# Moving half of the sample's query projections from the prompt's attention stage into the first MLP block

## What was changed

The query projections with m = 4 to 7 (12 of the 24) leave section B. In section C they take the place of the eight empty steps: eight stand one by one between the first eight hidden steps of the prompt's MLP, four behind them. The prompt's attention in section B is merged at 0.7 main steps for each key step in place of 1.05, as there are fewer main steps, and the eight modulation pieces begin at main step 1, 2.8 steps apart, in place of step 20 and 1.5 apart. The late rotations have a scratch buffer of their own, and the sample's attention scores wait only for the query half that they read.

```diff
-    main += [("rk", t, m) ...] + [("rq", t, m) for h in range(2) for t in range(3) for m in range(4 * h, 4 * h + 4)]
-    adas = [(20 + 1.5 * i, ("ada", 0, 2 + i // 2, i % 2)) for i in range(8)]
-    o += [("sec", "B")] + merge(main, attn(0, 1, 1.05), adas)
+    main += [("rk", t, m) ...] + [("rq", t, m) for t in range(3) for m in range(4)]
+    adas = [(1 + 2.8 * i, ("ada", 0, 2 + i // 2, i % 2)) for i in range(8)]
+    o += [("sec", "B")] + merge(main, attn(0, 1, 0.7), adas)
...
-    main = linear(0, "wo") + [("v", 1, b) for b in range(2, 10)] + b0[0][:8] + [("idle",)] * 8 + b0[0][8:] + b0[1] + b0[2]
+    main = linear(0, "wo") + [("v", 1, b) for b in range(2, 10)]
+    late = [("rq", t, m) for t in range(3) for m in range(4, 8)]
+    main += [x for i in range(8) for x in (b0[0][i], late[i])] + late[8:] + b0[0][8:] + b0[1] + b0[2]
...
+    RT = [..., [view(X0 + 64000, [352], F32), view(X0 + 54336, [352], F32)]]
...
+    ROPE_BUF = {x: 0 if x[1] == "halo" else n % 2 + (2 if x[0] == "rq" and x[2] >= 4 else 0) for n, x in enumerate(ROPES)}
+    ROPE_BUF = {x: {3: 1}.get(i, i) for x, i in ROPE_BUF.items()}
...
-                    q.wait_ge(rope_set, ("rq", 2, 7))
+                    q.wait_ge(rope_set, ("rq", 2, 4 * jp + 3))
...
-                            q.wait_ge(rope_set, ROPES[-1])
+                            q.wait_ge(rope_set, ("rq", 2, 3))
```

More of the change, by code:

```diff
@@ L248, in schedule @@
     main = [("rk", "halo", m) for m in range(2)] + [("v", 1, b) for b in (0, 1, 10, 11)]
-    main += [("rk", t, m) for t in range(3) for m in range(2)] + [("rq", t, m) for h in range(2) for t in range(3) for m in range(4 * h, 4 * h + 4)]
-    adas = [(20 + 1.5 * i, ("ada", 0, 2 + i // 2, i % 2)) for i in range(8)]
-    o += [("sec", "B")] + merge(main, attn(0, 1, 1.05), adas)
+    main += [("rk", t, m) for t in range(3) for m in range(2)] + [("rq", t, m) for t in range(3) for m in range(4)]
+    adas = [(1 + 2.8 * i, ("ada", 0, 2 + i // 2, i % 2)) for i in range(8)]
+    o += [("sec", "B")] + merge(main, attn(0, 1, 0.7), adas)
     o += [("gate0", 0), ("gate0", 1), ("coef", 1, 0), ("coef", 1, 1)]
     b0 = mlp(0, 0)
-    main = linear(0, "wo") + [("v", 1, b) for b in range(2, 10)] + b0[0][:8] + [("idle",)] * 8 + b0[0][8:] + b0[1] + b0[2]
+    main = linear(0, "wo") + [("v", 1, b) for b in range(2, 10)]
+    late = [("rq", t, m) for t in range(3) for m in range(4, 8)]
+    main += [x for i in range(8) for x in (b0[0][i], late[i])] + late[8:] + b0[0][8:] + b0[1] + b0[2]
     plans = [norm((0, "wo", 0), 2, 1, 1), norm((0, "wo", 1), 16.5, 1, 1, 3.5)]
@@ L409, in build_program @@
     DEN = view(X0 + 8192, [2, 512], F32)
-    RT = [[view(X0 + 12288 + i * 2048, [512], F32) for i in range(2)], [view(31232, [352], F32), view(X0 + 61440, [352], F32)]]
+    RT = [[view(X0 + 12288 + i * 2048, [512], F32) for i in range(2)], [view(31232, [352], F32), view(X0 + 61440, [352], F32)],
+          [view(X0 + 64000, [352], F32), view(X0 + 54336, [352], F32)]]
     HT = [view(X0 + 12288 + i * 2048, [512], F32) for i in range(3)]
@@ L461, in build_program @@
     ROPES = [x for x in STEPS if x[0] in ("rk", "rq")]
-    ROPE_BUF = {x: 0 if x[1] == "halo" else n % 2 for n, x in enumerate(ROPES)}
-    ROPE_PREV = {x: next((y for y in reversed(ROPES[:n]) if ROPE_BUF[y] == ROPE_BUF[x]), None) for n, x in enumerate(ROPES)}
+    ROPE_BUF = {x: 0 if x[1] == "halo" else n % 2 + (2 if x[0] == "rq" and x[2] >= 4 else 0) for n, x in enumerate(ROPES)}
+    ROPE_BUF = {x: {3: 1}.get(i, i) for x, i in ROPE_BUF.items()}
+    ROPE_PREV = {x: next((y for y in reversed(ROPES[:n]) if ROPE_BUF[y] == ROPE_BUF[x]), ("rk", "halo", 1) if ROPE_BUF[x] == 2 else None) for n, x in enumerate(ROPES)}
     made = {}
```

## What the kernel has to compute

```python
def layer0(yp, ys):                 # ada = silu(cond) @ ada_w[0] + ada_b[0], cut in six
    hp, hs = modulate(yp, sh1p, sc1p), modulate(ys, sh1s, sc1s)
    qp, kp, vp = qkv_project(hp, w_qkv)
    op = context_attention(qp, kp, vp, sink) @ w_o
    qs, ks, vs = qkv_project(hs, w_qkv)
    qs, ks = apply_axial_rope(qs), apply_axial_rope(ks)
    os = latent_window_attention(qs, ks, vs, cache_k, cache_v, sink) @ w_o
    yp, ys = post_norm_update(yp, op, g1p), post_norm_update(ys, os, g1s)
    yp = post_norm_update(yp, square(relu(modulate(yp) @ w1 + b1)) @ w2 + b2, g2p)
    ...                             # the sample's MLP; layer 1 with a convolution as mixer
```

## The kernel as it stood

| what | value |
|---|---|
| time, median of 3 runs | 1723.01 us (1721.77 to 1723.23) |
| the profiled execution's own time | 1729.26 us |
| its span, slowest core (core 1) | 1727.4 us |
| spans of the 8 cores | 1700.4 to 1727.4 us |
| busy: TensorE (PE) | 1544.9 us, 89% |
| busy: VectorE (DVE), ScalarE (ACT), GpSimd (POOL) | 696.0, 781.7, 311.9 us |
| loads of weight pieces (line 1060) | 111, each 1024.0 KB, 9.1 us from issue to landing |

### Profiler output for the unedited kernel

One profiled execution on the slowest core, in us unless ns is written; L12 is line 12 of the kernel. 1 busy time (PEld: TensorE's weight loads), 2 busy tenths in 40 slices (PEclk: granted clock), 3 DMA queues, 4 the chain that ended last, 5 costly groups with the idle time before them and its releaser, 6 DMA issues.

```text
span 1727.4 us, 33166 instructions; the slowest of 8 cores (1700.4 to 1727.4 us)
## 1 busy us (share of the span) xinstructions
PE 1544.9 (89%) x12360; PEld 756.3 (44%) x12360; DVE 696.0 (40%) x1257; ACT 781.7 (45%) x1281; POOL 311.9 (18%) x478
## 2 busy tenths in 40 slices
PE   0499698799998999999898999999998999999995
PEld 0144334133333554555555556556444444444444
DVE  0036445334443485542151573552041554342217
ACT  0356325544545164713333546732423446742355
POOL 1017533100000153400011032320010124100001
PEclk9899887689999999999999999999999999999998
DMA  9861944033872744955224252342433332564302
GB/s 173 169 219 17 160 79 67 1 50 50 129 109 32 174 68 66 161 99 83 42 50 82 43 94 54 66 81 50 76 68 58 74 73 56 119 139 78 74 1 98
DMA packets 28218, 146.06 MB, mean 85 GB/s; under 512 B 2464, under 2 KB 8096, under 8 KB 13216
## 3 DMA queue, kind: packets, MB, share of 16 engines
q0 software_dynamic: 16416, 116.79, 40.2%
q1 hardware_dynamic: 11648, 27.16, 4.8%
HBM read 250.25 MB, written 10.49 MB: 151 GB/s over the span
## 4 chain that ended last, share of the span: by engine, by line
PE 77%; ACT 7%; DMA 6%; issue 5%; DVE 4%; POOL 1%; ACTq 0%; DVEq 0%; POOLq 0%; SPq 0%
PE ps L655 32%; PE ps L665 21%; PE ps L688 7%; PE ps L710 4%; DMA RING<-W 4%; DMA RP<-xP 2%; PE ps L678 2%; PE ps L611 2%; PE ps L676 2%; PE ps L636 2%; PE ps L592 2%; PE ps L582 2%; ACT ARENA L754 2%; ACT ps L778 1%; PE ps L638 1%
## 5 line engine op out<-in xcount | busy, mean ns | idle before, releaser
L655 PE MATMUL ps<-ARENA,RING 128*128 128x512 bf16 (+2 forms) x2368 | 475.2, 355 | 4.5 <-ACT ARENA L780 1.8
L655 PEld LDWEIGHTS ps<-ARENA,RING 128*128 128x128 bf16 x2368 | 229.2, 98 | 233.9 <-issue 31.5
L665 PE MATMUL ps<-HP,RING 128*128 128x512 bf16 x1024 | 247.5, 392 | 2.7 <-DVE ARENA L967 2.7
L665 PE MATMUL ps<-HS,RING 128*128 128x352 bf16 (+1 forms) x1280 | 236.2, 340 | 6.5 <-ACT ARENA L780 4.3
L1060 POOL DMA_DIRECT2D RING<-W x111 | 60.7, 548 | 971.3 <-PE ps L655 382.7
L778 ACT ACTIVATE ps<-ps,VEC 128x512 f32<-128x512 f32 (+1 forms) x224 | 134.6, 601 | 221.1 <-PE ps L665 219.3
L986 DVE SCALAR_TENSOR_TENSOR ARENA<-ps,COEF,ARENA 128x352 f32<-128x352 f32 (+2 forms) x208 | 128.8, 631 | 237.8 <-PE ps L655 237.4
L986 DVE SCALAR_TENSOR_TENSOR RP<-ps,COEF,RP 128x512 f32<-128x512 f32 x160 | 119.1, 749 | 178.3 <-PE ps L655 178.0
L665 PEld LDWEIGHTS ps<-HS,RING 128*128 128x128 bf16 x1280 | 123.1, 98 | 113.7 <-issue 14.2
L754 ACT ACTIVATE ARENA<-ps 128x1024 bf16<-128x1024 f32 (+1 forms) x132 | 119.4, 905 | 100.2 <-PE ps L611 99.9
L665 PEld LDWEIGHTS ps<-HP,RING 128*128 128x128 bf16 x1024 | 97.0, 100 | 130.9 <-issue 40.6
(11 more groups left out here) (105 smaller groups left out, 1662.1 us busy)
## 6 DMA issues: line engine op xcount, KB each, us to landing
RING<-W POOLq DMA_DIRECT2D x111, 1024.0 KB, 9.1
ARENA<-xS SPq DMA_DIRECT2D x3, 1408.0 KB, 14.3
ARENA<-xS SPq DMA_DIRECT2D x1, 4224.0 KB, 21.4
RP<-xP SPq DMA_DIRECT2D x2, 2048.0 KB, 48.7
yP<-RP SPq DMA_DIRECT2D x8, 512.0 KB, 6.4
ARENA<-xH SPq DMA_DIRECT2D x1, 2048.0 KB, 19.8
yS<-ARENA SPq DMA_DIRECT2D x4, 512.0 KB, 2.8
yS<-ARENA SPq DMA_DIRECT2D x8, 256.0 KB, 2.2
```

What stands on the lines that cost most here:

```text
L655: i = pe.matmul(ps[:, b, 0:tw], slot[:, kc, m % 4 * 128:(m % 4 + 1) * 128], src[:, kc, c0:c0 + tw], start=kc == 0, stop=kc == 7)
L665: i = pe.matmul(ps[:, b, 0:tw], slot[:, kc, m % 4 * 128:(m % 4 + 1) * 128], H[s][:, kc, a0:a0 + tw], start=kc == 0, stop=kc == 7)
```

## Timing with the edit

New time over old: 0.990, so faster.

| | before | after |
|---|---|---|
| time, median | 1723.12 us (1721.77 to 1725.21) | 1705.74 us (1704.95 to 1707.87) |
| ratio after / before, 95% interval | | 0.990 (0.9883 to 0.9917) |
| span, mean of 8 cores (profiled execution) | 1714.9 us | 1696.8 us |
| spans of the 8 cores | 1700.4 to 1727.4 us | 1691.4 to 1704.4 us |

The kernel became faster by 17.4 us, 1.0%.

The account below looks back on a forecast made before the run. TensorE was taken to bound the kernel, except in section B's second half (queued modulation weights) and around the empty steps (idle, low clock). Terms: -17 + 5 - 10 = -22 us, giving 1701 us, between 1685 and 1715.

Parts of the forecast that it names:

- 17 us were forecast: Section B: 15.6 us of projections and 10 us of waits go, 9 us are added; section C begins about 17 us earlier.
- 5 us were to be won: From section C on: moved projections cost 5 us net, 10 us come back from the clock.
- I take 10 of the 14.9 us as gone: Second half of section B: earlier modulation loads remove 10 of 14.9 us of TensorE's waits for weights.
- The nine microseconds for attention steps without a projection between them: Section B: about ten key steps directly following another add 0.9 us each, mostly behind the exponential, 9 us.
- The idle 12.8 us of the empty steps takes up most of it: Section C: twelve moved projections cost about 18 us; 12.8 us of idle time absorbs most, leaving 5 us.
- The ten microseconds of clock: 302 to 414 us: with TensorE kept busy, half the work lost to the lower clock returns, 10 us.
- The slower rival: Second query weight's ring slot delays weights, VectorE and GpSimd stall MLP steps; no wait goes, about 1730 us; chance 0.06 slower.

## Looking back

### Why the prediction was right, and which terms were not

The time forecast was 1701 us (1685 to 1715), and 1705.74 us was measured: 17.4 us gained where 22 were forecast. The direction was right, and so was the reading that loads of weights held TensorE up in section B (the stage of the prompt's attention). That the number came so close is in part luck, as two errors largely cancel: section B became 26 us shorter where 17 us were forecast, and from there to the convolution 8 us were lost (12 us against the six cores before whose clock was not low there) where 5 us were to be won.

**The main cause is the spread of the modulation pieces.** With only the pieces put earlier and further apart (from step 1 of section B, 4.3 steps apart) and all projections left where they were, the kernel took 0.9887 (0.9865 to 0.9910) of the time before, and 0.9886 (0.9856 to 0.9915) on another chip; the whole change took 0.990 (0.9883 to 0.9917). With the projections moved and the pieces late the ratio was 0.9984 (0.9971 to 0.9998). Before, the eight pieces of the modulation came within 11 steps, each with 1024 KB of weights that wait for a slot of the ring. The issues of the loads in core 1's trace, with the median us from issue to landing; first before, 120 to 225 us:

```profile
RING<-W POOLq DMA_DIRECT2D x10, 1024.0 KB, 13.9
```

then with the pieces spread alone, 120 to 206 us:

```profile
RING<-W POOLq DMA_DIRECT2D x10, 1024.0 KB, 8.4
```

Ten loads of the same size land in 8.4 us in place of 13.9 us when fewer of them stand behind one another; the pieces that use them now start 9 to 11 us apart, before 4 to 9 us. When all eight pieces used one weight piece, late and close together as before, the ring waits were gone as well and section C began 17.2 us earlier: it is the loads, not the place of the steps.

**"I take 10 of the 14.9 us as gone" was too small a term.** All of it went, 10.2 to 15.1 us on every core, and with it time that the sum did not have. TensorE, core 1, before:

```profile
169.85 1.37 PE L592 MATMUL ps<-HS,RING 128*128 128x352 bf16 x8
177.13 1.04 PE L543 MATMUL ps<-RING,SILUC 128*32 128x128 bf16 x32 [5.92 <-DMA RING<-W]
178.10 2.53 PE L592 MATMUL ps<-HS,RING 128*128 128x352 bf16 x8
```

and its granted clock (last but two) in the two stretches before and behind that wait:

```profile
169.85:171.20 1.35, 1.35 (x10) 0.69 (x8) 1.25 (x3) 0.69 (x1) 1.21 (x2) 1.00 1.05 158
177.13:180.56 3.43, 3.43 (x40) 1.81 (x40) 0.48 (x2) 0.00 (x0) 0.59 (x1) 0.50 0.97 136
```

After 5.92 us of idleness the clock is 0.50, the level of 1.2 GHz, and the next modulation piece and projection take 1.04 and 2.53 us in place of 0.63 and 1.37. Three of the four waits (5.92, 3.51 and 4.62 us) have this behind them, some 1.5 us each, together 4 to 5 us. The Trainium skill, "TensorE: Matmul & The Clock Gate", Part 1, says that an idle array falls back to 1.2 GHz and that activity releases it; the trace agrees, 0.50 against 1.00. With 14.9 us of waits and 4 to 5 us of clock one comes to 19 or 20 us for core 1; the spread alone moved the start of section C by 20.1 us on that core (225.6 to 205.5) and by 18.5 us on the mean of the cores.

**The nine microseconds for attention steps without a projection between them were right in size.** They had been put at ten steps of 0.9 us. Scores waited 9.6 us for the exponential of the step before in the changed kernel, 14 times, against 1.2 us with the pieces spread and the projections in place: more waits, each shorter, 8.4 us in all. So taking 15.6 us of projections out of section B shortened it by only 7.5 us (206.0 to 198.5).

**"The idle 12.8 us of the empty steps takes up most of it" is the step that failed.** The twelve projections were to cost 5 us net where the prompt's MLP begins, from its first hidden step to the first step of its second matrix. That stretch grew by 15.5 us over before on the mean of the cores, and by 16.9 us over the spread alone (77.6 to 94.5 us). The idle time was no free room: it is still there. Core 3 over just this stretch, first before, then after (length, busy time of TensorE, its weight loads, VectorE, ScalarE and GpSimd, granted clock, DMA share, GB/s):

```profile
271.20:348.80 77.60, 59.71 (x295) 19.40 (x294) 34.48 (x53) 45.03 (x66) 11.12 (x14) 0.82 0.15 28
247.80:341.80 94.00, 76.33 (x421) 29.04 (x420) 51.16 (x93) 51.62 (x73) 36.78 (x39) 0.95 0.23 34
```

TensorE was idle for 17.9 us of it before and for 17.7 us after, with the twelve projections in it. How a wait stays can be seen beside a moved projection (line 597) on core 1, after:

```profile
263.32 0.39 PE L616 MATMUL ps<-ARENA 64*128 64x512 bf16 x2
267.85 0.64 PE L641 MATMUL ps<-ARENA 128*64 128x512 bf16 x2 [4.14 <-DVE HS L964]
...
270.38 2.53 PE L597 MATMUL ps<-HS,RING 128*128 128x352 bf16 x8
```

The product with the values (line 641) needs the PSUM banks of the attention unit before it, which VectorE must have read. It stands ahead of the projection in TensorE's order, so the projection waits behind it and then runs at the low clock, 2.53 us. Three such waits were there before (10.4 us, core 1) and three are there after (11.7 us). The Trainium skill, "TensorE: Matmul & The Clock Gate", Part 3, "The mechanism", says that matmuls start and end in program order; the trace agrees, as the projection began 2.5 us after the late product and not in the 4.14 us ahead of it, though another projection had used the same piece of weights at 259.57 us. That VectorE is slow to read has a row too: in the trace of core 3, where this wait is 4.14 us as well, its read of 0.21 us (line 964) began at 266.46 us, behind four operations of the norm and a square that had begun at 263.41 us. When the third of these waits was removed by another order of the banks, most of it turned up at the next scores, and the stretch fell by 1.8 us only. That VectorE's queue sets the pace there is argued from these rows; no run gave VectorE less to do.

**What the sum left out on the other side:** the moved steps take attention steps with them (31 products with the values stand in that stretch in place of 26), and fewer are left for later. From the second matrix to the sample's output projection the stretch took 215.8 us, against 222.5 us with the spread alone and 222.0 us on cores 2 to 7 before. Taken together the move brings 7.5 us in section B, costs 16.9 us in the MLP's first block and gets 6.7 us back: 3 us behind when the sample's output projection begins, 4.6 us at the convolution.

**The ten microseconds of clock were read from one core, and about half of them came.** They were half of 11 us from 302 to 342 us and of 10 us from 342 to 414 us. In the first window all cores ran low (0.60 on cores 0 and 1, 0.70 to 0.74 on the others), and there the clock did rise: by the two rows of core 3 above, an estimate of busy time times the missing share of the clock gives 10.7 us before and 3.8 us after, and the means of cores 2 to 7 before and of all cores after are 10.4 and 4.6 us. These 6 us are already in the 16.9 us. From 342 to 414 us the granted clock was 0.86 on cores 0 and 1 and 1.00 on the six others, which had nothing to win there. That the stretch from the start of section C to the first hidden step fell by 1.5 us on the mean of the cores, and with the spread alone the next one by 1.5 us, comes from cores 0 and 1 of that one execution: cores 2 to 7 took 48.7 and 77.6 us before, against 48.7 us after and 77.6 us with the spread alone.

**The slower rival did not come about.** It wanted two things: that the second query weight, which holds a ring slot through section B, delays other weights, and that VectorE and GpSimd stall the steps of the MLP. Nine loads landed in a median of 10.1 us in the changed kernel, and no core waited for the ring in section B. The waits for VectorE in the MLP's first block did stay (11.7 us on core 1, 10.4 us before).

### What to carry to other kernels

When weight pieces for small side work come in a cluster, count the loads, not the steps: spread them over the stage so that one is needed about as often as one can land, and here the idle time of the engine and the low clock behind it both went. Before filling idle time with moved work, look at which instruction the idle time ends with: if that instruction stands ahead of the moved work in an in-order engine, the work is added to the time and not put into the gap. Read a clock or an idle share on all cores before putting it in a sum.

### What the runs showed of the hardware that was not expected

- Idle time of TensorE cost more than its length behind some waits and not behind others: behind waits of 5.92, 3.51 and 4.62 us the modulation pieces took 1.04 to 1.05 us, behind waits of 0.47 to 3.00 us (the projections moved alone, core 1) they took 0.63 us.
- The slowest core changes from execution to execution. In the first execution of the changed kernel cores 3 and 7 ended at 1704 us and the others at 1691 to 1697 us, and the difference arose behind 795 us, where their granted clock up to 1307 us was 0.97 against 0.98 to 0.99. The mean of the 8 spans varied less than the slowest core in most runs: 1695.8 to 1697.6 us against 1705.0 to 1707.9 us in four executions of the changed kernel, 1705.7 to 1707.3 us against 1712.1 to 1719.9 us in nine with the projections moved alone.
